# A transformer block on eight cores: VectorE's order around three residual and merge steps

## The edit

At three places VectorE makes its low parts in another order. Block 53's comes in front of the second merged half instead of behind it. Block 60's moves from in front of residual 0 to behind its first half. The low parts of 127, 128 and 129 no longer stand in front of residual 1: 127 comes between its halves, 128 and 129 behind `lo_half(hT, 0, ...)`. The other engines' programs are the same.

```diff
--- before.py
+++ after.py
@@ -1331,6 +1331,8 @@
             ahead.to(makeable(last_block(("branch_b", 0))))
 
             for c in range(2):
+                if c == 1:
+                    ahead.to(ahead.next)
                 job_done(dve, ("branch_a", c))
                 STT(gate_sb[:, half_of(c)], gate_sb[:, half_of(c)], 1.0, one[c][:, :], ALU.add, ALU.mult)
                 dve.drain()
@@ -1350,7 +1352,7 @@
                         ).then_inc(xg_made, 1)
 
             dve.wait_ge(own_loaded, 32)
-            ahead.to(makeable(last_block(("out", 0), HALF)) - 1)
+            ahead.to(makeable(last_block(("out", 0), HALF)) - 2)
             for c in range(2):
                 job_done(dve, ("out", c))
                 residual(c, acc[c][:, :], 0)
@@ -1378,11 +1380,12 @@
                         hidT[v % 2][0][:, :, :].bitcast(f32), ALU.subtract).then_inc(hidT_lo, 1)
                     if 2 <= i < GROUPS:
                         ahead.to(last_block(("down", i - 2, 1)) + 4)
-            ahead.to(last_block(("ple", 0), HALF))
             for c in range(2):
+                ahead.to(last_block(("down", GROUPS - 1, 1) if c == 0 else ("proj", 1)))
                 job_done(dve, ("down", GROUPS - 1, c))
                 residual(c, pair_b[:, half_of(c)], 1)
             lo_half(hT, 0, one[0][:, :], hT_hi, 3, hT_lo)
+            ahead.to(last_block(("ple", 0), HALF))
             ahead.to(last_block(("ple", 1), HALF))
             lo_half(hT, 1, one[1][:, :], hT_hi, 4, hT_lo)
             ahead.to(N_BLOCKS)
```

## The computation

```python
h = rmsnorm(x, g_mix)                      # one projection: attention, DeltaNet, gates
merged = sigmoid(gate_a) * (y_a @ w_branch_a) + sigmoid(gate_b) * (y_b @ w_branch_b)
x = x + merged @ w_out                     # residual 0
gu = rmsnorm(x, g_ffn) @ w_gate_up
x = x + (silu(gu[..., :D_FF]) * gu[..., D_FF:]) @ w_down       # residual 1, D_FF = 2816
ple_gate = sigmoid(rmsnorm(x, g_ple) @ w_ple_gate)
x = x + ple_gate * (p @ w_ple_proj)
return rmsnorm(x, g_final)
```

## Where the time went without the edit

| what | value |
|---|---|
| median of 3 runs | 460.14 us |
| profiled execution, its own time | 460.4 us |
| profiled span, slowest core (7) | 458.6 us |
| spans of the 8 cores | 452.1 to 458.6 us |
| TensorE matmul busy | 425.8 us (93%) |
| VectorE busy | 336.9 us (73%) |
| ScalarE busy | 269.1 us (59%) |
| high part of a block, ScalarE L608 | 1.05 us |
| low part of a block, VectorE L612 | 1.22 us |
| residual: sum L1346, product L1349, VectorE | 0.68, 0.69 us |
| DMA, mean over the span | 189 GB/s |

### Its profile

The page is one execution under the profiler, slowest core; times in us unless marked ns, Lnnn a source line. Parts: engine busy times, 40 slices in busy tenths (PEclk is TensorE's granted clock), DMA queues, the critical chain, the costliest instruction groups (busy, mean ns, idle before and its releaser), DMA issues.

```text
span 458.6 us, 7542 instructions; the slowest of 8 cores (452.1 to 458.6 us)
## 1 busy us (share of the span) xinstructions
PE 425.8 (93%) x2885; PEld 366.4 (80%) x2885; DVE 336.9 (73%) x515; ACT 269.1 (59%) x463; POOL 23.2 (5%) x52
## 2 busy tenths in 40 slices
PE   5999999999999599999999899998898999998792
PEld 2779999999988399999998678876676888886581
DVE  3935987677898841548686797678988999878873
ACT  4933585972121343523206799766787778677485
POOL 1000100421000053000000000000000000000000
PEclk9799999999999959999999999999999999999887
DMA  7971481320115133152431999889999999999911
GB/s 217 316 214 63 89 190 47 70 56 15 46 47 183 46 94 94 37 176 85 177 109 50 320 328 308 297 225 333 323 284 297 324 336 340 328 310 340 337 43 46
DMA packets 24228, 86.45 MB, mean 189 GB/s; under 512 B 2784, under 2 KB 3072, under 8 KB 23808
## 3 DMA queue, kind: packets, MB, share of 16 engines
q1 hardware_dynamic: 21312, 76.38, 51.6%
q10 hardware_dynamic: 2096, 6.96, 5.2%
q0 software_dynamic: 784, 2.62, 3.1%
HBM read 84.89 MB, written 0.54 MB: 186 GB/s over the span
## 4 chain that ended last, share of the span: by engine, by line
PE 58%; DVE 19%; DMA 8%; ACT 6%; issue 4%; DVEq 4%; ACTq 1%; SPq 0%
PE acc L1436 12%; PE acc L1660 12%; DMA raw<-blocks 7%; PE six L1436 6%; PE six L1495 4%; DVE w L612 4%; PE six L1660 4%; PE acc L1425 3%; DVE kvb L1081 3%; PE acc L1432 3%; DVE Y L1221 2%; DVE solved L1218 2%; DMA x_sb<-x_t 2%; PE six L1558 2%; DVE wl L612 1%
## 5 line engine op out<-in xcount | busy, mean ns | idle before, releaser
L612 DVE TENSOR_TENSOR w<-raw,w 128x1024 fp32r<-128x1024 f32 x60 | 71.8, 1222 | 14.3 <-ACT w L608 10.9
L608 ACT ACTIVATE w<-raw 128x1024 fp32r<-128x1024 f32 x60 | 61.7, 1054 | 28.3 <-DMA raw<-blocks 15.7
L612 DVE TENSOR_TENSOR wl<-raw,wl 128x1024 fp32r<-128x1024 f32 x54 | 63.9, 1221 | 6.1 <-ACT wl L608 5.9
L1436 PE MATMUL acc<-h_new,w 128*128 128x320 f32 x376 | 64.0, 320 | 0.0
L608 ACT ACTIVATE wl<-raw 128x1024 fp32r<-128x1024 f32 x54 | 54.5, 1055 | 7.6 <-DMA raw<-blocks 7.4
L1436 PEld LDWEIGHTS acc<-h_new,w 128*128 128x128 f32 x376 | 58.0, 194 | 0.1
L1660 PE MATMUL acc<-wl,hT 128*128 128x512 f32 x204 | 50.6, 398 | 0.2
L1660 PEld LDWEIGHTS acc<-wl,hT 128*128 128x128 f32 x204 | 38.4, 191 | 9.8 <-DVE wl L612 0.9
L755 ACT ACT_TABLE_LOAD x19 | 24.4, 1283 | 16.0 <-PE six L1548 6.1
L1081 DVE SCALAR_TENSOR_TENSOR kvb<-convin,params,kvb 128x1024 f32<-128x1024 f32 x24 | 30.8, 1285 | 1.8
L1436 PE MATMUL six<-h_new,w 128*128 128x320 f32 x184 | 29.6, 312 | 0.0
(11 more groups left out here) (256 smaller groups left out, 747.5 us busy)
## 6 DMA issues: line engine op xcount, KB each, us to landing
raw<-blocks SPq DMA_DIRECT2D x130, 512.0 KB, 10.2
x_sb<-x_t SPq DMA_DIRECT2D x8, 512.0 KB, 11.0
raw_own<-blocks SPq DMA_DIRECT2D x6, 512.0 KB, 4.7
bias<-bias ACTq DMA_DIRECT2D x4, 640.0 KB, 8.1
aT_all<-masks ACTq DMA_DIRECT2D x1, 2048.0 KB, 14.9
aT_all<-gc_rows POOLq DMA_DIRECT2D x1, 2048.0 KB, 16.7
gains<-gains ACTq DMA_DIRECT2D x1, 1536.0 KB, 14.8
Lc<-aT_all POOLq DMA_DIRECT2D x16, 32.0 KB, 2.0
```

What stands on the lines that cost most here:

```text
L608: nc.scalar.activation(w_part(n, 0), raw_block(n), ACT.Copy).then_inc(hi_made, 1)
L612: nc.vector.tensor_tensor(w_part(n, 1), raw_block(n), w_part(n, 0).bitcast(f32), ALU.subtract).then_inc(lo_made, 1)
L1436: last = mm(bank_of(j)[:, :job.width], w_part(n, a)[:, part * P:(part + 1) * P], h, start=(first and a + b == 0), stop=(end and a == 1))
```

## On the chip

New time over old: 0.9942, so faster.

| | before | after |
|---|---|---|
| median of 20 runs each | 459.09 us (455.64 to 495.43) | 456.07 us (453.07 to 487.11) |
| ratio to before, 95% interval | | 0.9942 [0.9923, 0.9961] |
| mean of the eight cores' spans in the profiled execution | 455.2 us | 450.9 us |
| profiled execution: its time, and the span of its slowest core | 460.4, 458.6 us (core 7) | 458.02, 456.2 us (core 3) |

The change takes 2.7 us off (0.0058 of 459.09), with an interval of 1.8 to 3.5 us. Ratios and mean spans leave out executions in which a die was disturbed (longer, at a lower clock); the ranges of the table don't. Measured a second time, the same change gave 0.9939 [0.9913, 0.9965].

What follows compares the result with a forecast made beforehand. Transfers were taken to bound 345 to 425 us, and the residuals' wait behind block 129's low part the end; 3.1 us there plus 0.2 us from the front gave 3.3 us less, 456.8 us, range 455.2 to 459.2.

Steps and rivals of the forecast that it cites:

- the end: Residuals behind the last down product no longer wait for block 129's low part; gate product ends near 447.0 us, 3.1 less.
- the front: 314 to 330 us: shorter waits give about 0.5 us, then transfers bound 345 to 425 us; 0 to 0.3 us counted.
- The order of events at the end: First residual from 429.3 us, second to 433.4, rest of hT to 434.1, gate product from 435.3 to near 447.0 us.
- its own terms for the gate product: Gate product from 435.3 us: fourth block ends by 441.3, the other 24 products take 5.9 us, end near 447.0.
- New waits for two low parts: Behind residual 1, TensorE waits briefly for low parts of 127 and 128 that used to be ready; no size given.
- The rival named: Short waits for 127 and 128 keep TensorE's clock low; gate product 1.5 us later, 461.6 us in all; no separate chance.

## Afterwards

### Why the prediction was right in direction and size, and what of it missed

The prediction was 456.8 us from 460.1, 3.3 us less: 3.1 at the end and 0.2 from the front. Measured are 2.7 us less (456.07 from 459.09 us, ratio 0.9942 [0.9923, 0.9961]).

- **The cause.** The gain comes from both stretches, in parts of about the same size. At the end, VectorE's low part of the last block in front of the residual (block 129) waited for a transfer, both halves of the residual stood behind it, and TensorE waited behind them: 3.10 us on the slowest core of the kernel before, 0.17 us on every core after. With the low parts of 127, 128 and 129 moved and nothing else, the kernel took 456.4 us beside 458.07 us before (0.9961 [0.9932, 0.9989]). With only that of 129 moved it took 455.05 us (0.9943 [0.9915, 0.9971]), so what cost time there was this one landing, not VectorE's load in general. In front, block 53's low part was made behind the second merged half and block 60's ahead of residual 0, and TensorE waited 0.99 and 1.45 us. With these two moved and nothing else, the kernel took 456.04 us (0.9946 [0.992, 0.9972]).
- **The order of events at the end: right.** The prediction let residual 1 start 1.45 us ahead of the down product's end, the gate product start 4.5 us behind the start of the transposes, and the gate product end 16.25 us behind the down product. The trace has 1.36, 4.34 and 15.75 us. The sum had a slip: its own terms for the gate product, 6.0 us for four blocks and 5.9 us for the rest, end at 447.2 us and not at 447.0, which makes the gain at the end 2.9 us and not 3.1. The product took 11.24 us and not 11.9, since it ran at the full clock from its start. New waits for two low parts were expected; they are 0.48 and 1.10 us, and cost no clock.
- **The size of the end: too large.** The 3.1 us came from the slowest core of one trace, which had the longest such stretch of all eight: 19.4 us, where the others had 16.2 to 18.2 and the mean was 17.5 us. Over the cores the reordering saves 17.53 - 15.79 = 1.7 us there, and alone it took 1.5 us off the mean of the eight cores' spans and 1.7 us off the median time.
- **The front: the step that failed.** The prediction said that transfers bound the feed-forward part, where the DMA share is 1.00, and would absorb what the low parts of blocks 53 and 60 gain, and counted 0.2 us. Those two moves alone took 1.7 us off the mean span; on top of the moves at the end, or of useless products that fill TensorE's wait there, they add 0.9 us. Their local gain was also mis-sized: the stretch up to the first up product fell from 20.75 to 19.62 us, 1.1 us and not 0.5. A DMA share of 1.00 says that the DMA engines are busy throughout, not that the start of the stream can't move. Each transfer is issued 0.03 us behind the low part of the block eleven before it, so low parts made sooner start the stream sooner: block 76's transfer was issued 1.3 us earlier in every kernel with the two moves, and block 108's too, at an unchanged rate of about 327 GB/s. Block 127's low part started 0.6 to 1.3 us earlier.
- **The two errors have opposite signs**, about 1.5 us too much at the end and 0.7 to 1.5 us too little in front. That the total is only 0.6 us off is luck.
- **The clock.** The wait cost more than its length: behind it the granted clock was 0.57 on the slowest core, as the mean of 8 us at the two levels, four transposes took 1.11 us instead of 0.66 and the projection's products 2.91 instead of 1.65 us. With ten useless products in that wait, and everything else as before, the kernel took 456.43 us (0.9957 [0.9934, 0.9981]). In these runs the level went from 2.4 to 1.2 GHz there only behind a wait without work. The Trainium skill, TensorE: Matmul & The Clock Gate, Part 1, says that throttled is the default state and that activity releases it; the filled wait agrees, with 0.66 us for the transposes on all eight cores. The front's reordering probably gains in part by this: with it alone the wait was 2.3 us in the mean instead of 2.7, and the full clock held from the transposes to the gate product on five cores of eight instead of two, in one trace each. This is why the gains of the parts, 1.5 and 1.7 us, probably don't add up to the 2.35 us of the whole.
- **The rival named**, that new short waits would keep TensorE at the low clock and cost 1.5 us, did not happen: the clock behind residual 1 was 1.00 on the slowest core, and the transposes took 0.66 us on all eight.

What stays open: whether the parts truly overlap (the missing 0.8 us has a standard error of about 0.5), what each of the first two places brings without the other, and what the first two places bring together with block 129's low part alone moved. At the end that single move was better than all three: 0.9 us less mean span, with a standard error of 0.3.

### What to carry to other kernels

A converter that works ahead in a fixed order should not stand in front of an operation that the next engine waits for, when its own input may still be in flight: move behind that operation only the pieces whose transfers land late, and keep the ones that are already there in front. Price a wait of TensorE by its length and by what runs at half clock behind it, and take the size from all cores, since the slowest core of one trace is an extreme. A stage with a DMA share of 1.00 can still pass an earlier start on to its end, where an engine's progress issues the transfers.

### What of the hardware was not expected

- The granted clock fell behind waits of 1.8 to 2.3 us for the last hidden half on four cores of eight in the first trace of the changed kernel (twelve products in 4.54 to 4.62 us instead of 3.0), while in the kernel before waits of 1.92 to 2.30 us at the same place, on four cores, left it alone. So the length of one wait does not tell whether the clock is lost.
- At the residual's transposes the same: in the kernel before, gaps of 2.65 and 2.95 us behind the down product left cores 0 and 4 their clock (0.66 us for the transposes), and behind one of 2.20 us core 3 had lost it (1.07 us).
